# First attention and its output projection: the order of copies, rows, splits and squares changed

## The diff under test

Chunks are loaded in another order. PE runs the features of head 0 ahead of the turned values and begins three tiles of the projection with their first four blocks, where it began two. ACT copies features ahead of the exponentials in the first two steps, and squares one tile later, behind the next unit's high half. Splits of the first four units stand in steps 5 to 8, where three stood in steps 8 to 10. Six rows of the modulation (34 to 39) stand one at a time in steps 6 and 7 and in tiles 0 to 3, where three pairs stood in steps 5 and 6 and in tile 1.

```diff
--- before.py
+++ after.py
@@ -48,11 +48,11 @@
             add("adaT0", 1, split=False, first=8)
     add("adaT0", 2, split=False, first=9)
     add("dft", 1, 1280, False)
-    add("adaT0", 8, split=False, first=11)
+    add("adaT0", 7, split=False, first=11)
     for i in range(4):
         add("mixout", 1, first=i)
-        if i == 0:
-            add("adaT0", 1, split=False, first=19)
+        if i < 2:
+            add("adaT0", 1, split=False, first=18 + i)
     extra = [(0, len(p), 3)]
     for layer in range(2):
         if layer == 0:
@@ -831,10 +831,12 @@
             w = chunk(c_dft)
             P.wait_ge(*landed(c_dft))
             F.used(F.raw("adaT0"))
-            outs = []
+            outs, rows = [], []
 
             def mixout_begun():
                 j = len(outs)
+                if j == 2:
+                    rows.append(F.raw("adaT0"))
                 u, _ = F.take("mixout")
                 ps = take(RG, ("mo", j), (dve, ("h", "ffn0", j)))
                 outs.append((u, ps))
@@ -843,27 +845,31 @@
             for i in range(N0 + 3):
                 if 0 < i < N0:
                     scores0(i)
-                if i == 0:
-                    for e in range(2):
-                        values_turned(e)
                 if 0 <= i - 2 < N0:
                     turn0(i - 2)
                 if i in FEATURES:
                     fourier_features(FEATURES[i], w)
+                if i == 0:
+                    for e in range(2):
+                        values_turned(e)
                 if i in TOKENS:
                     fourier_tokens(TOKENS[i], w)
                     if i == 6:
                         F.used(c_dft)
-                if i == N0 + 1:
+                if i in (N0, N0 + 1):
                     mixout_begun()
                 if 0 <= i - 3 < N0:
                     values0(i - 3)
-                if i == N0 + 1:
+                if i == N0 + 2:
                     mixout_begun()
-                if i < 7:
+                if i < 5:
                     F.used(F.raw("adaT0"))
+                if i == 6:
+                    rows.append(F.raw("adaT0"))
+                if i == 7:
+                    F.used(rows[0])
             for j in range(8):
-                if j < 2:
+                if j < 3:
                     u, ps = outs[j]
                     product(u, ah, al, "a", ps[:, 0:T], 4).then_inc(*pe.up(("mo", j), ("unit", u)))
                 else:
@@ -871,6 +877,8 @@
                     ps = take(RG, ("mo", j), (dve, ("h", "ffn0", j)))
                     product(u, ah, al, "a", ps[:, 0:T]).then_inc(*pe.up(("mo", j), ("unit", u)))
                 if j == 1:
+                    F.used(rows[1])
+                if j == 3:
                     F.used(F.raw("adaT0"))
             mean_square_rest("ffn0")
             pe.note("layer0")
@@ -1534,20 +1542,24 @@
                 sc.activation(temp(("vf", e), (pe, ("v", e))), ps_of(("vf", e))[:, 0:T], ACT.Copy).then_inc(*act.up(("vf", e)))
                 if e == 1:
                     exponentials0(0)
-            for e in range(2):
-                A.wait_ge(*pe.at("v", e))
-                sc.activation(v0[:, e, :, :], ps_of(("v", e))[:, 0:T].rearrange("p (t c) -> p t c", t=2), ACT.Copy).then_inc(*act.up(("v", e)))
+            def features_out(hd):
+                for t in range(2):
+                    A.wait_ge(*pe.at("g", hd, t))
+                    sc.activation(temp(("g", hd, t), (pe, ("fo", hd))), ps_of(("g", hd, t))[:, 0:T], ACT.Copy).then_inc(*act.up(("g", hd, t)))
 
             c_dft = F.raw("dft")
             F.used(F.raw("adaT0"))
             for i in range(N0 + 3):
+                if i in FEATURES and i < 2:
+                    features_out(FEATURES[i])
+                if i == 0:
+                    for e in range(2):
+                        A.wait_ge(*pe.at("v", e))
+                        sc.activation(v0[:, e, :, :], ps_of(("v", e))[:, 0:T].rearrange("p (t c) -> p t c", t=2), ACT.Copy).then_inc(*act.up(("v", e)))
                 if 0 < i < N0:
                     exponentials0(i)
-                if i in FEATURES:
-                    hd = FEATURES[i]
-                    for t in range(2):
-                        A.wait_ge(*pe.at("g", hd, t))
-                        sc.activation(temp(("g", hd, t), (pe, ("fo", hd))), ps_of(("g", hd, t))[:, 0:T], ACT.Copy).then_inc(*act.up(("g", hd, t)))
+                if i in FEATURES and i >= 2:
+                    features_out(FEATURES[i])
                 if i in TOKENS:
                     hd = TOKENS[i]
                     A.wait_ge(*pe.at("fo", hd))
@@ -1571,19 +1583,25 @@
                     j = (i - 4) // 2 if i < 10 else 3
                     A.wait_ge(*dve.at("over", j))
                     sc.activation(ah[:, 4 + j, :], tv_of(("over", j)), ACT.Copy).then_inc(*act.up(("ah", 4 + j)))
-                if i >= N0:
-                    split(F.early(i - N0 + 1))
-                if i < 7:
+                if i < 5:
                     F.used(F.raw("adaT0"))
+                if i == 6:
+                    row = F.raw("adaT0")
+                if i == 7:
+                    F.used(row)
+                if 5 <= i < 9:
+                    split(F.early(i - 4))
             for j in range(8):
                 ahead = next_weights("mixout")
-                if j == 1:
-                    F.used(F.raw("adaT0"))
-                if j < 6:
+                if j < 7:
                     split(ahead)
-                square("ffn0", j, h, dve.at("h", "ffn0", j), ("ms", "ctx"))
-                if j == 6:
-                    split(ahead)
+                if j > 0:
+                    square("ffn0", j - 1, h, dve.at("h", "ffn0", j - 1), ("ms", "ctx"))
+                if j in (0, 2):
+                    row = F.raw("adaT0")
+                if j in (1, 3):
+                    F.used(row)
+            square("ffn0", KT - 1, h, dve.at("h", "ffn0", KT - 1), ("ms", "ctx"))
             act.note("layer0")
 
             def swiglu(layer, norm, after, free, ahead):
@@ -2135,24 +2153,32 @@
                     r = temp(("over", j), ("a", 4 + j))
                     V.wait_ge(*act.at("inv", j))
                     ve.tensor_tensor(r, ps_of(("o", j))[:, 0:T], ta_of(("over", j)), ALU.mult).then_inc(*dve.up(("over", j)))
-                if i < 7:
+                if i < 5:
                     ada(0, 12 + i)
+                if i == 6:
+                    row = F.raw("adaT0")
+                    ada_row(0, 34, row)
+                if i == 7:
+                    ada_row(0, 35, row)
+                    F.used(row)
                 if i in (5, 7, 9, 10):
                     V.wait_ge(*act.at("ah", 4 + j))
                     ve.tensor_tensor(al[:, 4 + j, :], r, ah[:, 4 + j, :].bitcast(F32), ALU.subtract).then_inc(*dve.up(("a", 4 + j)))
-                if i >= N0:
-                    split(F.early(i - N0 + 1))
+                if 5 <= i < 9:
+                    split(F.early(i - 4))
             m2 = dve.now()
             for j in range(8):
                 ahead = next_weights("mixout")
-                if j == 1:
-                    ada(0, 19)
-                if j < 6:
+                if j < 7:
                     split(ahead)
                 V.wait_ge(*m2)
                 residual("ffn0", j, "mo", mods[:, 0, 16 + j:17 + j])
-                if j == 6:
-                    split(ahead)
+                if j in (0, 2):
+                    row = F.raw("adaT0")
+                if j < 4:
+                    ada_row(0, 36 + j, row)
+                if j in (1, 3):
+                    F.used(row)
             dve.note("layer0")
 
             def swiglu(layer, norm, after, i, ahead):
@@ -2195,7 +2221,7 @@
                     V.wait_ge(*m3)
                     residual(after, j, ("down", layer), mods[:, layer, 40 + j:41 + j])
 
-            V.wait_ge(*m2)
+            V.wait_ge(*dve.at("ada", 0, 39))
             scaled(2, C("nf", 0, 8), mods[:, 0, 32:40])
             swiglu(0, "ffn0", "mix1", 2, ahead)
```

## The program it belongs to

```python
y = jnp.concatenate([fourier_mix(f_in), attn], axis=-1) @ w_out    # (256, 1024) @ (1024, 1024)
h = h + g1 * y
hn = modulate(rms_norm(h, norm_ffn_g[layer]), sh2, sc2)
h = h + g2 * swiglu(hn, ffn_w1[layer], ffn_w3[layer], ffn_w2[layer])
```

## The kernel as it stood

| | before |
| --- | --- |
| time, median of 3 (lowest to highest) | 1174.77 us (1172.77 to 1175.81) |
| the profiled execution's own time; its span | 1177.08 us; 1175.3 us |
| PE, DVE, ACT, POOL busy, share of the span | 96%, 70%, 50%, 7% |
| the chain that ended last, by engine | PE 86%, DVE 7%, ACT 5%, DMA 1%, issue 1% |
| first score of pair 7 on PE (L771) | starts at 116.98 us |
| first half of tile `mo` 0 on PE (k = 0 to 3) | starts at 126.12 us, after 1.76 us idle |
| last tile `mo` 7 on PE | starts at 150.06 us |
| last residual and square of this norm | 156.18 us (DVE), 156.69 us (ACT) |
| its mean square on PE, its spread on PE | 157.16 us, 160.60 us |
| PE busy in 120:125, 125:130, 130:135, 150:155 | 3.53, 3.77, 4.38, 3.01 us of 5 |
| DVE busy in 110:115, 115:120, 120:125 | 4.70, 4.34, 1.15 us of 5 |
| ACT busy in 110:115, 115:120, 120:125 | 3.19, 3.32, 5.00 us of 5 |

### Its profile

The page is one execution under the profiler, slowest core; times in us unless marked ns, Lnnn a source line. Parts: engine busy times, 40 slices in busy tenths (PEclk is TensorE's granted clock), DMA queues, the critical chain, the costliest instruction groups (busy, mean ns, idle before and its releaser), DMA issues.

```text
span 1175.3 us, 23850 instructions
## 1 busy us (share of the span) xinstructions
PE 1132.1 (96%) x10189; PEld 1069.5 (91%) x10189; DVE 822.7 (70%) x1493; ACT 587.4 (50%) x1072; POOL 88.0 (7%) x109
## 2 busy tenths in 40 slices
PE   8889889999998999999999999999999999999998
PEld 2776889999997999999989889879999999999998
DVE  6887569888885776645766788878554667677553
ACT  2545554455445545554456557653224545656332
POOL 0001000000011000011000111104500002000000
PEclk9899989999998999999999999999999999999999
DMA  9964369988881567550742422322123554855520
GB/s 390 396 221 149 129 233 357 358 309 333 330 346 72 215 256 279 182 179 11 288 164 88 144 86 96 108 72 73 39 73 131 178 194 164 341 200 192 197 78 14
DMA packets 32219, 225.34 MB, mean 192 GB/s; under 512 B 3569, under 2 KB 4721, under 8 KB 5105
## 3 DMA queue, kind: packets, MB, share of 16 engines
q1 hardware_dynamic: 30530, 221.21, 50.6%
q10 hardware_dynamic: 1584, 2.62, 0.7%
HBM read 222.76 MB, written 1.05 MB: 190 GB/s over the span
## 4 chain that ended last, share of the span: by engine, by line
PE 86%; DVE 7%; ACT 5%; DMA 1%; issue 1%; POOL 0%; DVEq 0%; POOLq 0%; ACTq 0%
PE bank L573 23%; PE bank L575 22%; PE bank L574 22%; DVE sb_wlo L1970 2%; PE bank L1091 2%; ACT sb_whi L1427 2%; DMA sb_ring<-in_ada 1%; PE bank L592 1%; PE bank L1113 1%; PE bank L601 1%; PE bank L1082 1%; PE bank L1279 1%; PE bank L1297 1%; PE bank L1293 1%; PE bank L664 1%
## 5 line engine op out<-in xcount | busy, mean ns | idle before, releaser
L573 PE MATMUL bank<-sb_xh,sb_whi 128*128 128x256 f32 x1480 | 417.9, 282 | 3.3 <-DVE sb_wlo L1970 2.2
L575 PE MATMUL bank<-sb_xh,sb_wlo 128*128 128x256 f32 x1480 | 410.4, 277 | 0.0
L574 PE MATMUL bank<-sb_xl,sb_whi 128*128 128x256 f32 x1480 | 410.4, 277 | 0.0
L1970 DVE TENSOR_TENSOR sb_wlo<-sb_ring,sb_whi 128x1024 fp32r<-128x1024 f32 (+1 forms) x197 | 239.6, 1221 | 124.6 <-ACT sb_whi L1427 124.2
L573 PEld LDWEIGHTS bank<-sb_xh,sb_whi 128*128 128x128 f32 x1480 | 278.7, 188 | 11.3 <-issue 7.8
L574 PEld LDWEIGHTS bank<-sb_xl,sb_whi 128*128 128x128 f32 x1480 | 278.6, 188 | 0.1
L575 PEld LDWEIGHTS bank<-sb_xh,sb_wlo 128*128 128x128 f32 x1480 | 278.2, 188 | 0.0
L1427 ACT ACTIVATE sb_whi<-sb_ring 128x1024 fp32r<-128x1024 f32 (+1 forms) x197 | 206.9, 1053 | 99.4 <-PE bank L575 84.2
L1970 DVE TENSOR_TENSOR sb_wlo<-sb_more,sb_whi 128x1024 fp32r<-128x1024 f32 x108 | 131.1, 1223 | 61.4 <-ACT sb_whi L1427 61.4
L573 PE MATMUL bank<-sb_hh,sb_whi 128*128 128x256 f32 x608 | 168.4, 277 | 0.0
L574 PE MATMUL bank<-sb_hl,sb_whi 128*128 128x256 f32 x608 | 167.8, 276 | 0.0
(11 more groups left out here) (400 smaller groups left out, 1843.1 us busy)
## 6 DMA issues: line engine op xcount, KB each, us to landing
sb_more<-in_w SPq DMA_DIRECT2D x34, 1024.0 KB, 6.0
sb_ring<-in_w SPq DMA_DIRECT2D x32, 1024.0 KB, 5.7
sb_ring<-in_adaT SPq DMA_DIRECT2D x23, 1024.0 KB, 7.4
sb_ring<-in_f SPq DMA_DIRECT2D x22, 1024.0 KB, 4.9
sb_more<-in_adaT SPq DMA_DIRECT2D x21, 1024.0 KB, 8.2
sb_ring<-in_gn SPq DMA_DIRECT2D x8, 1024.0 KB, 4.9
sb_ring<-in_gd SPq DMA_DIRECT2D x8, 1024.0 KB, 4.9
sb_ring<-in_up SPq DMA_DIRECT2D x8, 1024.0 KB, 8.3
```

Source lines behind the costliest of these rows:

```text
L573: te.matmul(out, wh, rh, start=start, stop=False, skip_group_check=skip)
L574: te.matmul(out, wh, rl, start=False, stop=False, skip_group_check=skip)
L575: return te.matmul(out, wl, rh, start=False, stop=stop, skip_group_check=skip)
L1970: ve.tensor_tensor(lo, x, hi.bitcast(F32), ALU.subtract).then_inc(*lo_dve.up(n))
```

## Measured

Run time went down by 0.68%.

The changed kernel takes 1168.09 us, the median of 6 runs (1164.97 to 1169.14), against 1175.29 us for the kernel before (1170.86 to 1176.02, 6 runs): a ratio of 0.9932 with a 95% interval of 0.9915 to 0.9949, or 8.0 us less (6.0 to 10.0). The forecast was 1162.3 us.

What follows compares the result with a forecast made beforehand. PE was taken to end the kernel nearly everywhere, but to wait from 80 to 160 us for in-order ACT and DVE queues. Gains of 4.5, 4.4, 3.3 and 1 us sum to 13.2; less 0.7, this gave 1162.3 us (1158 to 1168.5).

Steps and rivals of the forecast that it cites:

- First gain, features: Tokens of head 0: copying features ahead of the exponentials ends PE's wait and low clock, and helps the turned values: 4.5 us.
- off both the wait and the low clock: Tokens of head 0: the 2.37 us wait and the slow 3.52 us run both go, 2.4 + 1.6 us.
- at the turned values: Turned values on PE: the copies ahead of the exponentials also save about 0.5 us there.
- Second gain, tiles begun earlier: Projection: splits in steps 5 to 8 let PE begin tiles where idle, with three halves instead of two: 4.4 us.
- have room for the splits in steps 5 to 8: Attention steps 5 to 8: ACT and DVE can take the earlier splits; supports the 4.4 us.
- The deduction of 0.7 us: Tiles 0 to 3: moved rows make DVE 2.9 us a tile against PE's 2.8, so 0.7 us off.
- Third gain, squares: Projection's end: square behind next high half lets mean square follow the last tile within 1 us: 3.3 us, plus clock 1.0.
- For the clock: Norm after the projection: PE stays at full clock and the 2.08 us filler matmuls shrink: some 1 us.
- The way to a slower kernel: Early splits on the steps' chain, rows on the projection's: 9.2 + 5.1 against at most 11 us, near 1178 us; chance 0.03.

## Review

### Why the prediction was right in direction and too large in size

The forecast was 12.5 us less, from three gains and a deduction. The stage that the change acts on runs from the first score of the attention to the first scaled tile of the next norm. It became 8.64 us shorter, and the medians differ by 7.2 (by the ratio, 8.0). Of the 3.9 us that the stage fell short, 1.9 lie in the second gain and 2.4 in the third; the first gave 0.5 more than forecast. In what follows, the attention goes through eight pairs, the masks of a pair are VectorE's work on the scores, and a split is ScalarE's copy of 1024 weight columns to a high half and VectorE's subtraction to a low half.

**Main cause of the gain.** The 8.64 us are 5.0 won at the features, 5.6 won by tiles begun earlier and 1.85 won in the norm, less 3.8 lost at the early splits. First, TensorE no longer waits 2.37 us for copies of head 1's features that stood behind an exponential, and no longer runs the next matmuls at the lower clock: the masks of pair 2 come 5.0 us earlier, with the whole change and with this part alone. Second, TensorE begins three tiles of the projection while it waits for the last attention pairs: from the masks of pair 7 to the end of its last tile it takes 29.3 us in place of 34.9. Third, the squares no longer stand between its last tile and the norm. With the squares put back alone the kernel took 1172.02 us in place of 1168.09, and the stage was 4.86 us longer though TensorE's last tile ended at the same point.

**First gain, features (forecast 4.5 us): right.** Measured 5.0. The step "off both the wait and the low clock" held: the tokens of head 0 went from 3.52 to 1.99 us, and the wait ahead of them is gone. Of the 5.0, 1.2 came earlier, at the turned values, where 0.5 were forecast: two waits of TensorE, 0.74 and 0.53 us, are gone there.

**Second gain, tiles begun earlier (forecast 4.4 us, less 0.7 for rows): a wait was left out.** It was said that ScalarE and VectorE "have room for the splits in steps 5 to 8". By busy time they have; in their order they do not. VectorE takes a low half only when ScalarE has made the high half, which stands behind that step's exponentials and copies, and behind the low half VectorE's own masks of the next pair wait. The masks of pair 7 kept 1.2 of the 5.0 us. With the low halves alone moved one step later, the same work on the same engines, the masks came 3.83 us earlier, the stage ended 3.38 us earlier and the kernel took 1161.10 us (4 runs, each below all 6 of the changed kernel). The end of TensorE's last tile gained 1.8 us behind the first 5.0 (6.8 in all), where 3.7 were forecast; with the low halves a step later it gained 5.2. So this wait is the largest term that the forecast left out. That the stage of that run, 12.02 us shorter, comes so near the forecast is in part luck: its second gain is 1.5 us above the forecast and its third 2.4 below.

The deduction of 0.7 us for four rows of the modulation among the tiles was looked for on the wrong engine. TensorE ran its matmuls without a gap from 125.53 to 144.87 us (168 of them, 0.115 us each), so the rows cost it nothing up to its last tile. But VectorE, with these rows in its queue, had no idle time from 128.66 to 145.38, and the norm waits for it, as the next gain shows.

**Third gain, squares (forecast 3.3 + 1.0 us): the mechanism right, the sum not.** From the end of the last tile to the first scaled tile it was 8.0 us before and 6.15 after, so 1.85 us. For the order 1.35 came in place of 3.3: the last matmuls of the mean square start 2.75 us behind the last tile, where it was 4.10. The last residual does follow the last tile, but the mean square first waits 1.34 us, for GpSimd's sum up to the tile before it. That tile's residual started at 144.43, some 2.3 us after TensorE had ended the tile (an estimate: 24 matmuls of 0.115 us before 144.87), because VectorE's queue of rows, low halves and residuals had come no further. What the rows alone are worth in this was not measured. For the clock 0.5 came in place of 1.0: the last matmuls of the mean square took 0.50 us and not 1.01, but the granted clock fell right behind them, and the filler matmuls that hold up the spread of the norm took 2.08 us as before. What the forecast also missed is that second and third gain hang together: with tiles earlier on TensorE but the squares in their old place, the loop of high half, low half, residual and square sets the end, and 4.86 us are given back.

**The way to a slower kernel**, early splits on the chain of the steps and rows on that of the projection, was half of what happened: the early splits did land on the steps' chain, at 3.8 us and not 9.2, and the rows landed on VectorE's chain at the end, where the mean square's wait of 1.34 us bounds what they can have cost, the clock left aside.

VectorE's wait is a case of what the Trainium skill says in "Perfetto Trace Analysis", section "Tensor Engine Instruction (MATMUL, LD_WEIGHTS)", that ACT, DVE and GpSimd are strict FIFO. The trace agrees: the masks of pair 7 started at 115.60 us, directly behind a low half that had waited 2.78 us, though their scores began at 110.58.

### What to carry to other kernels

Room in busy time says little about an in-order engine: before a small job is put between two steps, ask which other engine's queue its input stands in, and what stands behind it. A job in two halves on two engines should leave a step between them; here that one line was worth 3.4 us of a stage of 76. And when a chain of two engines is shortened, look at what set the end beside it: with the squares in their old place, 4.86 of the 8.64 us were gone. Work that is put among the tiles can leave TensorE without a gap and still delay the norm behind it, if another engine's queue is full up to the end.

### What the runs showed of the hardware that was not expected

The rows among the tiles, and the squares behind the next high half, put GpSimd's sums of the squares beside VectorE's work. Timeline of GpSimd after, one sum, and of DVE after, the row of the modulation and the low half around it:

```profile
135.68 1.26 POOL L2745 TENSOR_TENSOR sb_sq<-sb_sq 128x256 f32<-128x256 f32 x1 [2.01 <-ACT sb_sq L1457]
```

```profile
135.08 1.27 DVE L2032 CUSTOM_DVE_ANT_0 sb_ring<-sb_ring,sb_cB,sb_col 128x1024 f32<-128x1024 f32 x1
136.28 1.75 DVE L1988 TENSOR_TENSOR sb_wlo<-sb_ring,sb_whi 128x1024 fp32r<-128x1024 f32 x1
```

The sum lasts 1.26 us and the low half 1.75; before the change the sums took 0.74 and the low halves 1.23 where they ran apart. The sum begins 0.60 us before VectorE goes on from the row to the low half (136.28), and it ends at 136.94, 0.66 us after that. The low half that starts at 136.28 is 0.52 us longer than usual. This fits one of the two standing still while the other reads, not both running slower. The Trainium skill says so in "SBUF — State Buffer", section "Who interferes with whom": a DVE instruction with two SBUF inputs contends with a GpSimd instruction that reads SBUF, and the pair of ports is an exclusive lock. The trace agrees with a lock, by those 0.66 and 0.52 us. With the squares put back alone, where the low half started later, the sum beside a row still took 1.26 us and the low half behind it 1.44. In the changed kernel four low halves are longer, by 1.7 us together, and they stand in VectorE's queue, which had no idle time up to the last residual. What the end lost by it was not measured; by the mean square's wait behind the last tile, 1.34 us, it is an estimated 1.3 us at most.

The clock is the other point. Behind gaps of 0.84 and 1.76 us TensorE kept 1.00 in the kernel before and fell to 0.66 (a mix of 2.4 and 1.2 GHz) with the feature order alone; its matmuls around the gaps are the same in both. From 85 to 95 us the kernel before had run at 0.82 and 0.84, and the other at 1.00; why the clock fell stays open. It cost 1.4 us of a gain of 5.0, so a forecast from rows at full clock was off by that much here, with the same idle gaps.
